# Expert layer: the second matrix one job later, its weights on GpSimd's queue, and router sums on four column groups

**Profile.** The page is one execution under the profiler, slowest core; times in us unless marked ns, Lnnn a source line. Parts: engine busy times, 40 slices in busy tenths (PEclk is TensorE's granted clock), DMA queues, the critical chain, the costliest instruction groups (busy, mean ns, idle before and its releaser), DMA issues.

```text
span 1996.5 us, 25946 instructions
## 1 busy us (share of the span) xinstructions
PE 1925.9 (96%) x10099; PEld 1216.5 (61%) x10100; DVE 590.6 (30%) x1070; ACT 354.1 (18%) x752; POOL 28.9 (1%) x50
## 2 busy tenths in 40 slices
PE   7999999999999999999999999999999999999998
PEld 4876444433334443443333348788888899888887
DVE  1541321111111111111011023554443377544332
ACT  1231211110111111111011023431010120310101
POOL 2200000000000000000000000000000000000000
PEclk8999999999999999999999999999999999999999
DMA  9949589999989979999999998323545433335410
GB/s 355 315 170 394 232 358 421 421 422 422 421 353 399 422 310 422 422 421 422 422 422 422 422 393 256 97 99 129 182 153 163 150 125 106 107 128 188 148 63 22
DMA packets 170670, 563.95 MB, mean 282 GB/s; under 512 B 10758, under 2 KB 110376, under 8 KB 118128
## 3 DMA queue, kind: packets, MB, share of 16 engines
q1 hardware_dynamic: 167648, 554.96, 71.7%
q0 software_dynamic: 2192, 7.34, 1.3%
q10 hardware_dynamic: 768, 0.76, 0.1%
HBM read 561.97 MB, written 1.05 MB: 282 GB/s over the span
## 4 chain that ended last, share of the span: by engine, by line
PE 79%; DMA 13%; SPq 4%; DVE 2%; issue 1%; ACT 1%; DVEq 0%
PE psum L850 15%; DMA ring<-in_w_dram 12%; PE psum L1202 11%; PE psum L878 9%; PE psum L1277 7%; PE psum L1323 6%; PE psum L995 5%; SPq L449 4%; PE psum L700 4%; PE psum L629 3%; PE psum L821 2%; PE psum L837 2%; PE psum L1223 2%; PE psum L1344 1%; PE psum L859 1%; DMA ring<-in_w_ada_dram 1%
## 5 line engine op out<-in xcount | busy, mean ns | idle before, releaser
L850 PE MATMUL psum<-ring,arena 128*64 128x512 f32 x2176 | 492.0, 598 | 37.4 <-DMA ring<-in_w_dram 37.4
L850 PEld LDWEIGHTS psum<-ring,arena 128*64 128x64 f32 x2176 | 152.5, 137 | 369.3 <-issue 255.2
L878 PE MATMUL psum<-ring,arena 128*64 128x512 f32 x1088 | 241.2, 595 | 3.9 <-ACT arena L1565 0.7
L2114 DVE TENSOR_SCALAR arena<-psum 128x512 f32<-128x512 f32 x34 | 23.5, 691 | 727.4 <-PE psum L859 727.4
L878 PEld LDWEIGHTS psum<-ring,arena 128*64 128x64 f32 x1088 | 77.5, 137 | 145.0 <-issue 144.1
L1277 PE MATMUL psum<-arena,ring 128*128 128x256 f32 x640 | 141.7, 379 | 0.0
L1277 PEld LDWEIGHTS psum<-arena,ring 128*128 128x128 f32 x640 | 121.4, 190 | 16.4
L1202 PE MATMUL psum<-arena,mixT 128*128 128x256 f32 x528 | 121.2, 380 | 3.4 <-DVE arena L2332 1.8
L1561 ACT ACTIVATE arena<-arena 128x512 f32<-128x512 f32 x34 | 21.4, 630 | 547.3 <-DVE arena L2114 547.3
L1202 PEld LDWEIGHTS psum<-arena,mixT 128*128 128x128 f32 x528 | 98.6, 190 | 16.4 <-DVE arena L2303 2.2
L1202 PE MATMUL psum<-ring,hT 128*128 128x256 f32 x352 | 83.3, 379 | 0.0
(11 more groups left out here) (415 smaller groups left out, 1975.2 us busy)
## 6 DMA issues: line engine op xcount, KB each, us to landing
ring<-in_w_dram SPq DMA_DIRECT2D x384, 1024.0 KB, 22.6
ring<-in_ffn_w_dram SPq DMA_DIRECT2D x66, 1024.0 KB, 5.1
ring<-in_w_ada_dram SPq DMA_DIRECT2D x24, 1024.0 KB, 11.2
ring<-in_odd_w_in_dram SPq DMA_DIRECT2D x16, 1024.0 KB, 5.5
ring<-in_even_w_in_dram SPq DMA_DIRECT2D x13, 1024.0 KB, 12.7
ring<-in_w_in_dram SPq DMA_DIRECT2D x12, 1024.0 KB, 17.7
ring<-in_w_out_dram SPq DMA_DIRECT2D x4, 1024.0 KB, 15.5
ring<-in_even_w_out_dram SPq DMA_DIRECT2D x4, 1024.0 KB, 5.2
```

Source lines behind the costliest of these rows:

```text
L850: mm = nc.tensor.matmul(bank[4 + q][64 * h:64 * h + 64, :], xg[:, k, SLOTS * r:SLOTS * (r + 1)], ring[(C_MOE + k) % RING][:, (2 * h + q) * ...
L878: mm = nc.tensor.matmul(bank[7][64 * h:64 * h + 64, :], act_T[:, at:at + 64], w[:, k, 512 * h:512 * h + 512], start=(f == 0), stop=(f == 7))
```

**Starting point.**

| what | value |
|---|---|
| time, median of 3 | 2005.14 us (2000.52 to 2005.53) |
| profiled execution, its own time | 1998.31 us |
| its span | 1996.5 us |
| TensorE matmul busy | 1925.9 us (96%) |
| bytes moved | 563.95 MB, mean 282 GB/s |
| first matrix (L850), matmuls | 492.0 us busy |
| second matrix (L878), matmuls | 241.2 us busy |

**Task.**

```python
def moe_ffn(h, w_router, b_router, w1, b1, w2, b2):
    logits = hf @ w_router + b_router
    top_val, top_idx = lax.top_k(logits, TOP_K)            # TOP_K = 4
    gates = jax.nn.softmax(top_val, axis=-1)
    ...
    def expert_block(args):
        xb, e = args
        hh = xb @ w1[e] + b1[e]                             # 1024 -> 2048
        return swiglu_clamped(hh) @ w2[e] + b2[e]           # 1024 -> 1024
    ...
    out = jnp.einsum('tk,tkd->td', gates, y)
```

**Patch.** The second matrix of job e runs after the first matrix of job e+1. Gather, gate transposes, activation transposes and scatter follow it. The loads of the second matrix's four chunks go from SyncE's queue to GpSimd's (the first expert's stay), with their own counter of uses; the last job's second matrix runs after the loop. In the router's sums, the products that took one 32, one 32 and one 64 column group, partly ahead of a wait, become four groups of 32 columns one after another, all behind the waits.

```diff
+FIRST_CHUNKS, SECOND_CHUNKS = 8, 4
...
             with sp.Fori(0, E_N - 1) as e:
-                last_job = sp.value_load(jobs[0:1, bass.ds(e + (2 * LISTED + 2), 1)], min_val=0, max_val=PER_EXPERT * 48)
-                expert_chunks(e + 1, lambda j: sp.wait_ge(S.job_chunk, last_job + (j + 1)))
+                last_job = sp.value_load(jobs[0:1, bass.ds(e + (2 * LISTED + 2), 1)], min_val=0, max_val=FIRST_CHUNKS * 48)
+                for j in range(FIRST_CHUNKS):
+                    sp.wait_ge(S.first_used, last_job + (j + 1))
+                    first_chunk(e + 1, j)
...
+            pool.wait_ge(S.ends_listed, 1)
+            with pool.Fori(0, E_N - 1) as e:
+                last_job = pool.value_load(jobs[0:1, bass.ds(e + (2 * LISTED + 2 + E_N), 1)], min_val=0,
+                                           max_val=SECOND_CHUNKS * 48)
+                for j in range(FIRST_CHUNKS, PER_EXPERT):
+                    pool.wait_ge(S.second_used, last_job + (j - FIRST_CHUNKS + 1))
+                    pool.dma_start(ring[(C_MOE + j) % RING][:, :],
+                                   w2_view[bass.ds(e + 1, 1), j - FIRST_CHUNKS].rearrange("a p k n -> p (a k n)")) \
+                        .then_inc(S.pool_loaded, 16)
...
-                for k in (2 * j, 2 * j + 1):
-                    nc.tensor.matmul(bank[6][0:E_N, 0:T], router_in[:, k, :], hT[:, k * T:(k + 1) * T],
-                                     start=(k == 0), stop=(k == KT - 1))
                 pe.wait_ge(S.proj_saved, N_WIN + j + 1)
                 pe.wait_ge(S.xm_ready, j + 1)
                 for k in (2 * j, 2 * j + 1):
-                    nc.tensor.matmul(bank[6][64:P, 0:T], router_sq[:, k, :], sq[:, k * T:(k + 1) * T],
-                                     start=(k == 0), stop=(k == KT - 1))
-                    mm = nc.tensor.matmul(bank[6][32:64, 0:T], two_by_d, x_by_m[j % 2][:, (k % 2) * T:(k % 2 + 1) * T],
-                                          start=(k == 0), stop=(k == KT - 1))
+                    mixed, squared = (v[:, k * T:(k + 1) * T] for v in (hT, sq))
+                    for g, (w, v) in enumerate(((router_in[:, k, :], mixed),
+                                                (two_by_d, x_by_m[j % 2][:, (k % 2) * T:(k % 2 + 1) * T]),
+                                                (router_sq[:, k, 0:E_N], squared), (router_sq[:, k, E_N:2 * E_N], squared))):
+                        mm = nc.tensor.matmul(bank[6][E_N * g:E_N * (g + 1), 0:T], w, v, start=(k == 0), stop=(k == KT - 1))
...
                 first_matrix(weights, r, range(KT))
                 first_bias(pair, r)
-                scatter(1 - r, e)
+                if not first:
+                    weights = pe.value_load(jobs[0:1, bass.ds(pair * 2 + (LISTED + r - 1), 1)], min_val=0, max_val=E_N - 1)
+                    second_matrix(weights, e - 1)
                 if r == 0:
                     pe.wait_ge(S.picks_built, pair + 3)
                 pe.wait_ge(S.half_saved, e)
-                gather(range(4 * r, 4 * r + 3), bank[6])
+                gather(range(4 * r, 4 * r + 4), bank[6])
+                pe.wait_ge(S.hidden_read, e + 1)
+                turn_gates(r, e + 1, bank[5][:, 0:T]).then_inc(S.gathered, 1)
                 turn_act(e)
-                gather((4 * r + 3,), bank[6])
-                turn_gates(1 - r, e + 2, bank[5][:, 0:T]).then_inc(S.gathered, 1)
-                second_matrix(weights, e)
+                scatter(1 - r, e)
...
             with pe.Fori(1, turns) as i:
                 for r in range(2):
                     expert(i, r)
+            weights = pe.value_load(jobs[0:1, bass.ds(turns * 2 + (LISTED - 1), 1)], min_val=0, max_val=E_N - 1)
+            second_matrix(weights, turns * 2 - 1)
             scatter(1, turns * 2, last=True).then_inc(S.pass_over, 1)
```

More of the change, by code:

```diff
@@ L91, with moe_loads @@
 HG_ALL = 4 * HG_STEPS
+def moe_loads(n):
+    if n < C_EIN:
+        return 0
+    return E_N if (n - C_MOE) % RING < FIRST_CHUNKS else 1
 def hg_steps_before(half):
@@ L193, in shape_constants @@
     return early, late
-NAMES = """ada_saved ada_turned c_loaded c_turned alibi_loaded vec_loaded x_loaded early_loaded bias_loaded lam_loaded moe_loaded late_loaded cmp_loaded
+NAMES = """ada_saved ada_turned c_loaded c_turned alibi_loaded vec_loaded x_loaded early_loaded bias_loaded lam_loaded moe_loaded pool_loaded cmp_loaded
 ident_loaded vec_turned vec_saved c_cleared c_ready x_turned x_ready lam_dots lam_spread lam_exp bias_ready
@@ L201 @@
 sums_ready sums_saved sums_turned tok_root tok_terms top_ready e_ready masks_ready ranks_ready gates_ready gates_turned gates_saved
-tok_loaded tok_turned tok_saved ends_listed count_ready diag_ready rstd_spread rstd_saved first_gathered first_saved st_turned
+tok_loaded tok_turned tok_saved ends_listed count_ready diag_ready rstd_spread rstd_saved first_gathered first_saved
 masks_built picks_built gathered half_saved xg_ready st_saved hidden hidden_read glu_ready sig_ready act_ready act_turned act_saved
 y_saved pass_over b1_even b1_odd jobs_listed jobs_turned
-moe_step job_chunk
+moe_step first_used second_used
 rot_ready ret_v_ready ret_scores ret_weighted ret_out ret_sq ret_ssq ret_root
@@ L248, in two_layer_program @@
         arena = sbuf("arena", 15900)
-        jobs = sbuf("jobs", 2 * LISTED + 2 + E_N, I32, rows=1)
+        jobs = sbuf("jobs", 2 * LISTED + 2 + 2 * E_N, I32, rows=1)
         psum = ctx.enter_context(nc.psum_tensor("psum", [P, 8 * 512], F32))
@@ L400, in two_layer_program @@
         ADA_HOME = [bank[5][:, 384:400], bank[2][:, 0:16], bank[3][:, 0:16]]
+        w2_view = w2[0].rearrange("e (c p k) n -> e c p k n", p=P, k=2)
         block = ctx.enter_context(nc.Block())
@@ L438, in _ @@
             w1_view = w1[0].rearrange("e (k p) n -> e k p n", p=P)
[L439 to L449, removed]
@@ L451, in _, with first_chunk @@
-            expert_chunks(0, lambda j: slot_free(C_MOE + j))
+            def first_chunk(e, j):
+                sp.dma_start(ring[(C_MOE + j) % RING][:, :], w1_view[bass.ds(e, 1), j].rearrange("a p n -> p (a n)")) \
+                  .then_inc(landed[(C_MOE + j) % RING], 16)
+            for j in range(FIRST_CHUNKS):
+                slot_free(C_MOE + j)
+                first_chunk(0, j)
+            for j in range(FIRST_CHUNKS, PER_EXPERT):
+                slot_free(C_MOE + j)
+                sp.dma_start(ring[(C_MOE + j) % RING][:, :], w2_view[0, j - FIRST_CHUNKS].rearrange("p k n -> p (k n)")) \
+                  .then_inc(landed[(C_MOE + j) % RING], 16)
@@ L457, in _, with expert_done @@
             sp.wait_ge(S.count_ready, 1)
-            last_job = sp.value_load(jobs[0:1, 2 * LISTED + 1:2 * LISTED + 2], min_val=0, max_val=PER_EXPERT * 48)
-            column_chunks(C_EIN, even_w_in_2[0], 14, 3352, order=EIN_ORDER,
-                          also_free=lambda j: sp.wait_ge(S.job_chunk, last_job + (j + 1)))
+            last_job = sp.value_load(jobs[0:1, 2 * LISTED + 1:2 * LISTED + 2], min_val=0, max_val=48)
+            def expert_done(j):
+                if j < FIRST_CHUNKS:
+                    sp.wait_ge(S.first_used, last_job * FIRST_CHUNKS + (j + 1))
+                else:
+                    sp.wait_ge(S.second_used, last_job * SECOND_CHUNKS + (j - FIRST_CHUNKS + 1))
@@ L461, in _ @@
+            column_chunks(C_EIN, even_w_in_2[0], 14, 3352, order=EIN_ORDER, also_free=expert_done)
             column_chunks(C_EOUT, even_w_out_2[0], 4, D)
@@ L520, in _ @@
             pool.wait_ge(S.mix_saved, UNITS)
-            pool.dma_start(late_sb, late).then_inc(S.late_loaded, 16)
+            pool.dma_start(late_sb, late).then_inc(S.pool_loaded, 16)
+            pool.wait_ge(S.ends_listed, 1)
+            with pool.Fori(0, E_N - 1) as e:
+                last_job = pool.value_load(jobs[0:1, bass.ds(e + (2 * LISTED + 2 + E_N), 1)], min_val=0,
+                                           max_val=SECOND_CHUNKS * 48)
+                for j in range(FIRST_CHUNKS, PER_EXPERT):
+                    pool.wait_ge(S.second_used, last_job + (j - FIRST_CHUNKS + 1))
+                    pool.dma_start(ring[(C_MOE + j) % RING][:, :],
+                                   w2_view[bass.ds(e + 1, 1), j - FIRST_CHUNKS].rearrange("a p k n -> p (a k n)")) \
+                        .then_inc(S.pool_loaded, 16)
             pool.wait_ge(S.ssq_ready, 2)
+            pool.wait_ge(S.x_ready, 8 + 1)
             for i, v in enumerate((cmp_w1_k_2, cmp_w1_v_2)):
@@ L532, in arrived @@
             def arrived(n):
-                pe.wait_ge(landed[n % RING], 16 * (n // RING + 1 + (E_N if n >= C_EIN else 0)))
+                pe.wait_ge(landed[n % RING], 16 * (n // RING + 1 + moe_loads(n)))
             def cols(n, m=256):
@@ L832, in scatter @@
                 pe.wait_ge(S.y_saved, before)
-                pe.wait_ge(S.st_saved, before + 1)
+                pe.wait_ge(S.st_saved, before)
                 for t in range(4):
@@ L852, in first_matrix @@
```

(59 more changed lines are left out.)

**After the run.** New time over old: 1.0098, so slower.

The change made the kernel slower: 2022.07 us median (2018.88 to 2023.73, four executions) against 2005.21 us, a ratio of 1.0098 with a 95% interval of 1.0080 to 1.0116. The profiled execution of the changed kernel has a span of 2019.2 us, 22.7 us more than before. The traced execution of the kernel before took 1998.31 us, 6.9 less than the median, so differences between the two traces come out larger than the 16.9 us between the medians.

What follows compares the result with a forecast made beforehand. The experts' stage was taken as bound by weight transfers at about 422 GB/s. 2005 + 13 (doubled experts) + 9 (end) - 2 (router sums) is about 2025, taken as 2020 us for refilled idle queue; range 2000 to 2034.

Steps and rivals of the forecast that it cites:

- What bounds the stage: Experts' stage: weight transfers at about 422 GB/s bound it, so hiding the activation's latency behind the next first matrix buys nothing.
- The experts that run twice: Experts' stage: after each of two such experts the queue idles about 6.7 us more, 13 us in all.
- The end: End of the experts' stage: the last second matrix follows the one before, its four chunks start late; 7 to 12 us.
- The router sums: Ahead of the experts' stage: sums in four column groups should save 1 to 3 us.
- idle queue that the next stage's chunks and TensorE's slack would fill: Whole kernel: some idle queue may be refilled, so about 2025 us was taken as 2020.
- The rival, two queues that refill during the stalls: Experts' stage: four second chunks refill during the stalls, both dips vanish, about 1988 us; faster was given 0.21.

**Why the prediction was nearly right, and where it was not.**

Forecast were 2020 us, slower; measured were 2022.07 against 2005.21, ratio 1.0098 (1.0080 to 1.0116). The main causes: at the two experts that run twice the transfer queue stands empty 11.3 us longer, and the end of the stage is 15.7 us longer; the router sums give 6.2 us back.

**What bounds the stage: right.** I had argued that the experts' stage is bound by transfers at 422 GB/s, so that hiding the activation behind the next job's first matrix buys nothing. In the changed kernel the engines move 422 GB/s between the dips, as before. Cutting two jobs out of 34 from the old kernel saved 20.9 us, near the 24.3 us in which its queue stood empty, and not the 53 us of TensorE's work in them (two jobs of 26.6 us).

**The experts that run twice: right in mechanism and size.** I had said that an expert that runs twice frees its second matrix's buffers a whole job later, and that this empties the queue 6.7 us longer each time, 13 us in all. The trace has a new hole of 6.9 us at the first such expert and of 7.1 us at the second. The first hole is 0.9 us longer at one of them (11.9 against 11.0) and 3.6 us shorter at the other (9.7 against 13.3), and in sum the queue is empty 35.6 us instead of 24.3, 11.3 us more. With one job per expert (tokens beyond 64 left out), so that none runs twice, the change costs 5.0 us instead of 16.3: these two experts make some 11.3 us of the loss. That both figures are 11.3 is luck in part, as each difference of times is uncertain by 3 to 5 us. That the new hole comes from the later release is read from the trace: the last of the following expert's eight chunks lands at 620.0 us, the next chunk is issued at 623.9, and the second matrix's come only at 639.3. No run had the new order in one queue, so the runs do not divide these 11.3 us, or the whole loss, between the order and the queue.

**The end: the term was too small.** I gave 7 to 12 us to the last second matrix, which now follows the one before it; from the last first matrix's end to the last scatter's it is 15.7 us more (31.3 against 15.6). Another second matrix is 7.0 of it, as forecast. The rest is 7.4 us of waiting for four chunks that could only be issued from 1187 us on, where my range left 5 at most, and 1.5 us because that matrix ran in 8.56 us instead of 7.09, for which I had nothing. I had named the late release and the sharing with the next layer's chunks as reasons for the wait; with those chunks held back it shrank by 2.4 us only, and the time did not change by more than its noise. What is left is the late release and a counter that all four chunks share: the first had landed at 1194.3 us, TensorE began when the last had, at 1203.6. How much a counter for each chunk would save was not tried.

**The router sums: too small.** I allowed 1 to 3 us, without a sum, about what one of the four sets saves; the new sums alone, in the kernel before, gave 6.2 us (ratio 0.9969, 0.9957 to 0.9981). TensorE is busy without a gap through the first of them (50.00 of the 50 us from 150 to 200 us) and goes from one set straight to the next, and each fell from 3.2 to 1.0 us, 8.9 in all, of which 6.2 reached the end. The four column groups run together: their matmuls start within 0.01 us of each other. The Trainium skill, in TensorEngine Tiling (Array Packing), Theoretical Speedup, gives up to four times for a dimension of 32 or less, and this trace, 3.2 to 1.0 us, agrees.

**How near the number came is luck in part.** The end was 6 to 7 us more than the 9 I had put in, the router sums gave 4 us more than the 2, and the two errors partly cancelled. My terms made 2025; I took off 5 for idle queue that the next stage's chunks and TensorE's slack would fill. No run shows that.

**The rival, two queues that refill during the stalls: it fell.** I had given as the strongest case against me that four chunks loaded during the stalls would make both dips vanish, 1988 us. GpSimd does refill its four buffers inside the first hole (from 585.3 us), but these are chunks that one queue had brought before its hole began, and the dips grew from 24.3 to 35.6 us.

**What I had not seen: the queue is not neutral.** I had taken the second queue for a mere change of place. With the old order of work and the old releases it costs 28.1 us by itself (2030.87 us, ratio 1.0142), more than the whole change, because its chunks overtake those that TensorE needs first: 12.7 us from issue to landing, against 18.8 us on SyncE's. While both queues have chunks under way, the engines serve both: at the end of that run's stage the chunks that TensorE waits for arrive 5.0 us apart (1202.80 and 1207.79), in one queue 2.5 us apart (1172.55 and 1175.03). The Trainium skill, in DMA: Bandwidth & Descriptors, Queues, rings and completion order, says that each DMA engine takes turns between the queue rows for which it has work; the doubled distance agrees. So an expert's second chunks have landed when its first matrix ends, the two holes are 42.8 us instead of 24.3, and the last first-matrix chunk comes late.

**The sum of the parts.** 11.3 us for the doubled experts and 15.7 at the end, less 6.2 for the router, make 20.8 us, where 16.3 to 16.9 were measured. The 11.3 and the 15.7 come from two traces, and these differ by 22.7 us, not 16.9: 6.3 less at the start, 12.9 more from there to the end of the last first matrix (11.3 of it in the holes), 15.7 more at the end and 0.4 behind it. The traced execution of the kernel before was 6.9 us faster than the median of its kind, that of the changed kernel 1.2. So the 4 us need no hidden gain. Part of that lead is at the stage's start: the sixteen matmuls ahead of its first matrix ran at a granted clock of 1.00 in that execution, and the first matrix began at 216.5 us; in the two other traces with the old router sums it began at 218.4 and 219.6. The rest of the lead stays open.

**What to carry to other kernels.**

In a stage bound by transfers, look only at when buffers come free and when the queue has nothing to load; moving work so that a group of buffers is released one job later costs as much as the queue then stands empty, and again as a longer end. A second queue for a part of a stream gave no rate here, where one queue already filled the engines, and it took away the order of arrival: what is needed last landed early, in place of what is needed first. A counter for each buffer, where work can start on the first to land, is worth trying; it was not tried here. Where several small column groups stand one after another on a busy TensorE, count what placing them side by side saves over all repeats, not for one alone: here 8.9 us on TensorE, 6.2 of it in the kernel's time.

**What the runs showed that I had not expected.**

Moving the second matrix's loads to another queue, with the same bytes, releases and order of work, made the kernel 1.4% slower, at an unchanged 422 GB/s outside the holes.

After the wait at the end TensorE began its last second matrix at the lower clock. The changed kernel's window from 1201 to 1205 us (length, busy time and count of each engine, granted clock, DMA share, GB/s):

```profile
1201.00:1205.00 4.00, 1.41 (x4) 0.53 (x6) 0.00 (x0) 0.00 (x0) 0.00 (x0) 0.50 1.05 351
```

The granted clock is 0.50, the 1.2 GHz level, after 7.4 us without a matmul; the matrix took 8.56 us, the one before it 7.09. From 1207 to 1212 us the granted clock is 1.00 again.
